# Query weights loaded in the merge with two query groups in its gaps, a turned one-hot table, and expert rows loaded in the gates stage

## The edit

Merge: `wout` moves to other memory, so all eight `wq` and the sub keys load at the start, ahead of any wait. `y` shrinks to two buffers. PE makes the first two query groups of tile 0 inside the merge. Keys: the queries of these groups are left out there. `hot` is laid out [query, slot m, rank k]; the slot numbers are written out in full, so that both inputs of the comparison run over adjacent elements; the last tile's lookup is done by DVE. Gates: SP loads the first two blocks of v, POOL fetches the first three expert rows, and the last store is cut in four parts with a semaphore each. Experts: tiles of memory are rearranged, there are R = 11 row buffers, five of them outside `stage`; the first `gt` waits for the first part alone; tile 0 is finished inside the loop (L2133 and the lines round it are the same otherwise), and all five results have a buffer of their own.

```diff
 phase_merge
-    wout = sb("wout", 66, [P, KD, D])
+    wout = sb("wout", 155, [P, KD, D])
...
-            for k in range(KD // 2, KD):
-                sp.dma_start(wq[k][:], A["w_peer_q"][0, k * P:(k + 1) * P, :]).then_inc(wq_in, 16)
-
-            sp.wait_ge(S["ob_psum"], NT)
-            for k in range(KD // 2):
+            for i in range(2):
+                sp.dma_start(skey_raw[:, i, :], A[f"sub_keys_{i + 1}"][0]).then_inc(sk_in, 16)
+            for k in range(KD):
                 sp.dma_start(wq[k][:], A["w_peer_q"][0, k * P:(k + 1) * P, :]).then_inc(wq_in, 16)
...
+            def first_queries(g):
+
+                pe.wait_ge(wq_in, 16 * KD)
+                pe.wait_ge(S["ya_ready"], NT)
+                pe.wait_ge(S["h_ready"], 2)
+                for j in range(4):
+                    m = 4 * g + j
+                    for k in range(KD):
+                        mm = pe.matmul(PS[:, g, j * P:(j + 1) * P], wq[k][:, m * P:(m + 1) * P], hT[:, k, 0:P], start=k == 0, stop=k == KD - 1)
+                mm.then_inc(q_psum, 1)
...
+            first_queries(0)
             turn(NT - 1)
+            first_queries(1)
 phase_keys
+                if i < 2:
+                    return
...
-                dve.tensor_tensor(hot[:].rearrange("p n k m -> p (n k) m"),
-                                  rank[:].rearrange("p h i k -> p (h i k)").unsqueeze(2).broadcast_to((P, NQ * TOPK, TOPK)),
-                                  slot[:].unsqueeze(1).broadcast_to((P, NQ * TOPK, TOPK)), ALU.is_equal).then_inc(S["hot_ready"], 1)
-            dve.wait_ge(S["picked"], NT)
+                if t == NT - 1:
+
+                    dve.wait_ge(S["picked"], NT - 1)
+                dve.tensor_tensor(hot[:], rank[:].rearrange("p h i k -> p (h i) k").unsqueeze(2).broadcast_to((P, NQ, TOPK, TOPK)),
+                                  slot[:].unsqueeze(1).broadcast_to((P, NQ, TOPK, TOPK)), ALU.is_equal).then_inc(S["hot_ready"], 1)
+            dve.wait_ge(S["hot_ready"], NT)
+            sync(dve.tensor_tensor(hot[:], hot[:], topf[(NT - 1) % 2][:].unsqueeze(3).broadcast_to((P, NQ, TOPK, TOPK)), ALU.mult))
+            src = hot
+            for half in halves:
+                w = half.shape[2]
+                sync(dve.tensor_tensor(half[:], src[:, :, 0:w, :], src[:, :, w:2 * w, :], ALU.add))
+                src = half
 phase_gates
+            sp.wait_ge(h_split, 2)
+            for i in range(2):
+                sp.dma_start(vraw[i][:], A["v_experts"][0, i * P:(i + 1) * P, :]).then_inc(v_in[i], 16)
...
+            for i in range(PARTS):
+                keys = slice(i * NKEYS // PARTS, (i + 1) * NKEYS // PARTS)
+                sp.dma_start(A["gates"][BLOCKS - 1, :, keys, :], stage[1][:, keys, :]).then_inc(parts[i], 16)
...
+            pool.wait_ge(h_split, 2)
+            for n in range(AHEAD):
+                gather(pool, A, eidx, steps, rows, row_in, n)
 phase_experts
-                        for stored in env["gates_stored"]:
-                            sp.wait_ge(stored, 16 * (BLK // 2 + 1))
+                        sp.wait_ge(env["gates_stored"][0], 16 * (BLK // 2 + 1))
+                        sp.wait_ge(env["gates_stored"][1], 16 * (BLK // 2))
+                        sp.wait_ge(env["gates_parts"][0], 16)
...
-                if n == len(EARLY):
+                if n == LATE:
...
+                if q == first_done:
+                    squared(0)
+                if q == first_done + 1:
+                    rooted(0)
```

More of the change, by code:

```diff
@@ L1620, in sync @@
                 step.wait()
-            for t in range(NT):
+            for t in range(NT - 1):
                 pool.wait_ge(S["hot_ready"], t + 1)
-                sync(pool.tensor_tensor(hot[:], hot[:], topf[t % 2][:].unsqueeze(2).broadcast_to((P, NQ, TOPK, TOPK)), ALU.mult))
+                sync(pool.tensor_tensor(hot[:], hot[:], topf[t % 2][:].unsqueeze(3).broadcast_to((P, NQ, TOPK, TOPK)), ALU.mult))
                 src = hot
                 for half in halves:
-                    w = half.shape[3]
-                    ins = pool.tensor_tensor(half[:], src[:, :, :, 0:w], src[:, :, :, w:2 * w], ALU.add)
+                    w = half.shape[2]
+                    ins = pool.tensor_tensor(half[:], src[:, :, 0:w, :], src[:, :, w:2 * w, :], ALU.add)
                     if src is hot:
@@ L1751, in top16 @@
                 return ins
[L1753 removed]
+            sync(dve.tensor_copy(slot[:], C["slot"].unsqueeze(2).broadcast_to((P, TOPK, TOPK))))
             for t in range(NT):
@@ L1816, with gather_order, gather @@
 TB = 64
+PARTS = 4
+SLOTS = GT * H * TOPK
+LAG = 2 * TOPK
+AHEAD = 3
+def gather_order():
+    steps = [("u", k) for k in range(LAG)]
+    for k in range(SLOTS):
+        steps.append(("v", k))
+        if k + LAG < SLOTS:
+            steps.append(("u", k + LAG))
+    return steps
+def gather(pool, A, eidx, steps, rows, row_in, n):
+    kind, k = steps[n]
+    t, j = divmod(k, H * TOPK)
+    slot = n % len(rows)
+    pool.indirect_dma_start(out=rows[slot][:], out_offset=None, in_=A["u_experts" if kind == "u" else "v_experts"][0],
+                            in_offset=bass.IndirectOffsetOnAxis(ap=eidx[:, t, j:j + 1], axis=0)).then_inc(row_in[slot], 16)
 def phase_gates(nc, A, env):
@@ L1830, in phase_gates @@
     u = [sb(f"u{i}", 106 + 4 * i, [P, D]) for i in range(4)]
-    env["env"].update(h=h, u=u)
+    vraw = [sb(f"vraw{i}", 46 + 4 * i, [P, D]) for i in range(2)]
+    rows = [sb(f"rows{i}", at, [P, D]) for i, at in enumerate((54, 58, 62, 10, 203, 176, 180, 184, 188, 192, 196))]
+    v_in = [nc.alloc_semaphore(f"v_in{i}") for i in range(2)]
+    row_in = [nc.alloc_semaphore(f"row_in{i}") for i in range(len(rows))]
+    parts = [nc.alloc_semaphore(f"gates_part{i}") for i in range(PARTS)]
+    steps = gather_order()
+    eidx = env["eidx"]
+    env["env"].update(h=h, u=u, vraw=vraw, rows=rows, v_in=v_in, row_in=row_in, steps=steps, gates_parts=parts)
     h_split, u_in = sem("gt_h_split"), sem("gt_u_in")
@@ L1942, in phase_experts @@
     x, h, u, gffn, stat = (env[k] for k in ("x", "h", "u", "gffn", "stat"))
-    eidx, egate, htok = (env[k] for k in ("eidx", "egate", "htok"))
+    eidx, egate, htok, vraw, rows, v_in, row_in, steps = (env[k] for k in ("eidx", "egate", "htok", "vraw", "rows", "v_in", "row_in", "steps"))
     NCH = NEXP // P
@@ L2031, in _, with fetch @@
                 sp.wait_ge(S["y_ready"], t + 1)
[L2032 to L2034 removed]
+                sp.dma_start(y_dram[t], y[t]).then_inc(y_out, 16)
+            sp.wait_ge(y_out, 16 * NT)
         @block.gpsimd
         def _(pool):
[L2038 to L2043 removed]
+            def fetch(n):
+                if n == LATE:
+                    for part in env["gates_parts"]:
+                        pool.wait_ge(part, 16)
                 if n >= R:
@@ L2046, in gather @@
                     pool.wait_ge(S["dotted" if was == "u" else "summed"], w + 1)
-                t, j = divmod(k, H * TOPK)
-                pool.indirect_dma_start(out=rows[n % R][:], out_offset=None, in_=A["u_experts" if kind == "u" else "v_experts"][0],
-                                        in_offset=bass.IndirectOffsetOnAxis(ap=eidx[:, t, j:j + 1], axis=0)).then_inc(row_in[n % R], 16)
-            for n in range(R - PER):
-                gather(n)
+                gather(pool, A, eidx, steps, rows, row_in, n)
+            for n in range(AHEAD, R - PER):
+                fetch(n)
             for q in range(NCH):
                 for n in range(PER * q + R - PER, min(PER * (q + 1) + R - PER, len(steps))):
-                    gather(n)
+                    fetch(n)
                 e, c = divmod(q % (2 * QUAD), QUAD)
@@ L2229, in _ @@
                 dve.tensor_tensor(a[q % 2][LO][:], gl[q % 2][:], a[q % 2][HI][:], ALU.subtract).then_inc(S["a_lo"], 1)
-            for t in range(NT):
+                if q == first_done:
+                    variance(0)
+                if q == first_done + 1:
+                    finish(0)
+            for t in range(1, NT):
+                variance(t)
                 finish(t)
```

147 lines of the change are left out of this document (72 added, 75 removed).

## The computation

```python
x = x + gt1 * rmsnorm(merged @ w_out, g_mix_post)          # "merge"
h2 = rmsnorm(x, g_ffn_pre) * (1 + sc2) + sh2
q = (h2 @ w_peer_q).reshape(n, 8, 2, 128)                  # "keys"
v1, i1 = top_k(q[:, :, 0] @ sub_keys_1.T, 16)
v2, i2 = top_k(q[:, :, 1] @ sub_keys_2.T, 16)
top_s, top_j = top_k(v1[..., :, None] + v2[..., None, :], 16)
idx = take_along_axis(i1[..., :, None] * 128 + i2[..., None, :], top_j)
gate = softmax(top_s)                                      # "gates"
act = gelu(h2 . u_experts[idx]) * gate                     # "experts"
x = x + gt2 * rmsnorm(sum(act * v_experts[idx]), g_ffn_post)
```

## Baseline

| | us |
|---|---|
| three runs | 2374.95, 2358.22, 2373.9 |
| median | 2373.9 |
| the profiled execution | 2370.11 |
| its span | 2368.3 |
| PE busy | 2099.3 (89%) |
| DVE busy | 1608.1 (68%) |
| POOL busy | 951.2 (40%) |
| ACT busy | 814.7 (34%) |
| DMA over the span | 227 GB/s |

### Its profile

The page is one execution under the profiler, slowest core; times in us unless marked ns, Lnnn a source line. Parts: engine busy times, 40 slices in busy tenths (PEclk is TensorE's granted clock), DMA queues, the critical chain, the costliest instruction groups (busy, mean ns, idle before and its releaser), DMA issues.

```text
span 2368.3 us, 34981 instructions
## 1 busy us (share of the span) xinstructions
PE 2099.3 (89%) x12419; PEld 1831.0 (77%) x12419; DVE 1608.1 (68%) x3188; ACT 814.7 (34%) x1532; POOL 951.2 (40%) x738
## 2 busy tenths in 40 slices
PE   6997888688897996177599999999999999999997
PEld 6894676566764996166499898898989899999896
DVE  2323356333324799699488888888888888888888
ACT  3313244332232111199333333333333333333333
POOL 0001011000000145400377676767767676777672
PEclk9998899899998998599799999999999999999998
DMA  7311232333241000134799999999999999999994
GB/s 247 108 40 53 71 107 90 105 97 132 65 187 73 1 2 1 36 142 195 268 375 357 362 364 356 368 351 368 364 356 372 355 364 366 354 373 356 362 366 172
DMA packets 193494, 537.67 MB, mean 227 GB/s; under 512 B 19797, under 2 KB 76410, under 8 KB 191610
## 3 DMA queue, kind: packets, MB, share of 16 engines
q1 hardware_dynamic: 119376, 267.53, 31.8%
q0 software_dynamic: 73728, 268.47, 29.6%
q10 hardware_dynamic: 298, 0.55, 0.1%
HBM read 505.35 MB, written 31.15 MB: 227 GB/s over the span
## 4 chain that ended last, share of the span: by engine, by line
PE 42%; DMA 6%; DVE 6%; issue 2%; DVEq 1%; ACT 1%; SPq 0%; POOLq 0%; POOL 0%
PE PS L2133 19%; PE PS L2145 18%; DMA u<-in_u_experts 5%; PE PS L2122 4%; DVE second L1889 2%; DVE first L1888 1%; DMA vraw<-in_v_experts 1%; DVE first L1884 1%; DMA gates<-stage 1%; DVE vacc L2196 1%; DVE v_l L2223 0%; DVE rows L2182 0%; PE PS L1905 0%; ACT uT_h L2068 0%; DVE yo L2209 0%
## 5 line engine op out<-in xcount | busy, mean ns | idle before, releaser
L2048 POOL DMA_INDIRECT rows<-in_u_experts,eidx x256 | 419.8, 1640 | 223.4 <-POOLq L160 142.6
L2133 PE MATMUL PS<-h_hi,uT_h 128*128 128x384 f32 x1024 | 355.2, 347 | 0.0
L2133 PE MATMUL PS<-h_hi,uT_l 128*128 128x384 f32 x1024 | 344.7, 337 | 0.0
L2133 PE MATMUL PS<-h_lo,uT_h 128*128 128x384 f32 x1024 | 343.7, 336 | 0.0
L2196 DVE SCALAR_TENSOR_TENSOR vacc<-rows,egate,vacc 128x1024 f32<-128x1024 f32 x254 | 329.5, 1297 | 2.2
L2182 DVE SCALAR_TENSOR_TENSOR rows<-rows,htok 128x1024 f32<-128x1024 f32 x256 | 310.5, 1217 | 7.0 <-DMA rows<-in_u_experts,eidx 7.0
L2172 DVE TENSOR_TENSOR uT_l<-PS,uT_h 128x512 fp32r<-128x512 f32 x256 | 177.2, 692 | 198.8 <-ACT uT_h L2068 198.8
L2145 PE MATMUL PS<-v_h,a_h 128*128 128x512 f32 x768 | 310.7, 405 | 0.0
L2145 PE MATMUL PS<-v_l,a_h 128*128 128x512 f32 x768 | 299.9, 391 | 0.0
L2048 POOL DMA_INDIRECT rows<-in_v_experts,eidx x256 | 272.3, 1064 | 59.0 <-issue 43.9
L2068 ACT ACTIVATE uT_h<-PS 128x512 fp32r<-128x512 f32 x256 | 153.4, 599 | 365.9 <-PE PS L2122 365.9
(11 more groups left out here) (343 smaller groups left out, 3572.1 us busy)
## 6 DMA issues: line engine op xcount, KB each, us to landing
u<-in_u_experts SPq DMA_DIRECT2D x128, 512.0 KB, 8.0
vraw<-in_v_experts SPq DMA_DIRECT2D x128, 512.0 KB, 5.7
gates<-stage SPq DMA_DIRECT2D x6, 4096.0 KB, 11.5
gt<-gates SPq DMA_DIRECT2D x32, 768.0 KB, 9.7
wada_b<-in_w_ada SPq DMA_DIRECT2D x16, 1024.0 KB, 5.2
wada<-in_w_ada SPq DMA_DIRECT2D x8, 1024.0 KB, 12.1
kc<-in_cache_sb_k SPq DMA_DIRECT2D x8, 1024.0 KB, 7.7
vc<-in_cache_sb_v SPq DMA_DIRECT2D x8, 1024.0 KB, 5.6
```

The lines of the kernel that those rows point to most:

```text
L2048: pool.indirect_dma_start(out=rows[n % R][:], out_offset=None, in_=A["u_experts" if kind == "u" else "v_experts"][0], in_offset=bass.Indir ...
L2133: mm = pe.matmul(PS[:, 1, 0:DN], uT[q % 2][w][:, k, :], h[m][:, k, :], start=k == 0 and (w, m) == PASSES[0], stop=k == KD - 1 and (w, m) = ...
```

## Timing with the edit

Faster: a run takes 1.5% less time than it did.

The changed kernel took 2332.49 us (median of 4 runs, 2327.24 to 2335.88), the kernel before 2369.44 us (2358.22 to 2374.95) on the same chip: a ratio of 0.985, with a 95% interval from 0.982 to 0.988, so 37 us less. The profiled execution of the changed kernel took 2334.51 us with a span of 2332.2, against 2370.11 and 2368.3. The median lies inside the range of the forecast, 5.5 us above its 2327. But the terms did not come out as forecast, and the largest miss led to a faster kernel.

What follows compares the result with a forecast made beforehand. PE was taken to bound the chunk loop, so gains lay before it and in the tail: 31.5 - 1.5 + 13.6 + 0 = 43.6 us off 2370.1, forecast 2327 us, range 2310 to 2345 (likeliest case 2315 to 2335).

Steps and rivals of the forecast that it cites:

- Start of the keys: Merge into keys: two query groups made early and sub keys already loaded move the keys forward by 12.5 us.
- The table: Keys, five one-hot tables on DVE: adjacent 2-byte inputs run at the copy's faster rate, gaining 10.6 us; slow end 0.
- The last lookup: End of the keys: DVE does the last lookup instead of waiting 16.07 us for POOL; gain 8.4 us, range 6.6 to 8.4.
- The gates: Gates: POOL's three added row fetches may hold DVE, 0 to 2.8 us; cost taken as 1.5 us.
- Start of the experts: Experts' start: outputs begin 16.6 us earlier, less 1.0 for low clock and 2.0 for u waits; net 13.6, bounds 8 to 18.
- with waits for u as in the earlier trace rows: 2.0 off: Experts' start: about 3 MB of DMA debt when PE gets going makes PE wait for u, costing 2.0 us.
- DMA's debt: Experts' start: about 3 MB still to be moved by DMA when PE gets going, at 361 GB/s.
- The loop: Loop over the chunks: bound by PE, whose work there the change leaves as it is.
- The tail: After the loop: tile 2 starts 1.2 us earlier, against perhaps 1 us lost in the loop; net 0.
- the lost microsecond in the loop: Loop: tile 0's finish moved there, 2.5 us of DVE and two ACT table loads, absorbed but for perhaps 1 us.
- DMA takes back the start of the experts: Rival, experts: DMA at 0.97 and late u hold PE, only the keys' gain stays, 2342 us; chance 0.13.
- The forecast's own sign of failure: Prediction is wrong if PE waits in the chunk loop, or the first gates product waits for gt, not POOL's fetches.

Runs made afterwards that it cites:

- a faster kernel: Changed kernel with u(4), u(5) issued early, each later gt behind the next u, POOL's first product behind two fetches: 2309.18 us, 0.976 of the kernel before.
- the experiment: Changed kernel with the last tile's lookup back on POOL, DVE waiting for it: 2342.38 us, ratio 0.989 against the kernel before.

## Afterwards

### Why the forecast was right, and where it was not

- **Start of the keys**, 12.5 us: 13.3 to the first score. PE ends its second group 88.5 us behind the first projection, where the working has 88.6 (761.4 less 672.8); the way from there to DVE takes 4.4 us, not 5.1. The working has the sub keys in place but does not say that 1.9 of the gain is the wait for them. In the profile shown, 11.7 are left when DVE has sorted tile 0's scores, since PE's next group took 8.93 us and not 7.31; in the profiles with PE's clock full there the 13.3 stay.
- **The table**, 10.6: 10.6. Taking the rate of the copy over that of all two-input rows was right, and the still input is the reason. The Trainium skill ("VectorE: DVE Perf Modes", The perf-mode tier table and What auto-detection actually checks) gives a bf16 operation with two inputs twice the rate if every tensor has a step of one, and the trace agrees: 2.29 us for the table, 4.43 for the product with the still topf.
- **The last lookup**, 8.4: 8.2 by the experiment. The 16.07 us of waiting against 7.4 of work would give 8.7; POOL is 0.45 us quicker in the turned shape.
- **The gates**, 1.5 lost: nothing, 149.9 us in both. POOL's fetches took 1.42, 1.28 and 1.02 us there, not 0.94. The contention that the Trainium skill ("GPSIMD Engine Reference", Specifications) states was weighed at up to 2.8 us for DVE; here the fetches cost DVE none: its operations take 0.55, 0.33 and 0.68 us beside them and behind them. The row of 6.67 us that the forecast sets beside the rule for two inputs is a TENSOR_SCALAR with one tensor as input; a two-input row shows it too, 2.50 us beside POOL's cast of h where it is 0.55 later.
- **Start of the experts**, 16.6 earlier, 3.0 of it lost: 15.8 earlier and 8.5 lost. The mechanism ahead of the outputs was right, to 0.8 us. The step that failed is the last one, "with waits for u as in the earlier trace rows: 2.0 off": it took DMA's debt as bytes spread over all loads. The loads were said to be asked for two chunks ahead, 18 us; u(4) is needed 13.5 us behind the first outputs and was issued at 4.2, so some 9 ahead, with gt in front of it, and took 15.2.
- **The loop**, left as it is: 1.4 lost, by more waits for u.
- **The tail**, 0: 1.5 gained. Tile 2's result starts 1.77 us behind ACT's square, before 3.15; the lost microsecond in the loop does not show.

The timeline of the tail, tile 2:

```profile
2317.36 1.02 ACT L2140 ACTIVATE htok<-PS 128x1024 f32<-128x1024 f32 x1 [2.55 <-PE PS L2212]
...
2319.13 1.28 DVE L2276 SCALAR_TENSOR_TENSOR yo<-PS,stat,gffn 128x1024 f32<-128x1024 f32 x1
```

The sum was forecast at 43.6 and is 38.4 without the execution's own 2.3. That it is only 5.2 short is in part luck: the experts and their loop gave 5.9 where 13.6 were forecast, and the gates and the tail made up 3.0 of these 7.7 for reasons of their own. The rival "DMA takes back the start of the experts" came true in large part (9.9 of 15.8 us), and SP's order decides it: with gt behind u the loss in the loop is gone, while DMA is as full (0.96). The forecast's own sign of failure, PE waiting in the loop (over 10 us), did appear.

### To carry to other kernels

Where one queue carries loads with different deadlines, order them by deadline. A large transfer that nobody needs for four chunks cost the urgent one behind it up to 6 us here, where its bytes at the rate of DMA as a whole gave 2. An earlier start is only worth what the next load in the chain can follow, so look up for each load when it is issued and when it is needed, and look at what was issued just ahead of each load that is waited for, however short the waits are. And a start moved forward can be read only against marks inside the trace: executions differ by 11 us ahead of the change.
